# Retention's products with v and the state as three one-pass matmuls of high and low parts

## The diff under test

The three decayed operands of a step lie side by side in one buffer, without double buffering. ScalarE copies them to fp32r (high), and VectorE subtracts (low) in a new piece L at the head of the odd places. The state and v are split in the same way; high v is written by ScalarE straight from the transposed v, into two buffers at the end of another region. Each float32 product becomes three fp32r matmuls. The saves of three tiles of x have a semaphore of their own, and three semaphores of the engines' own order become one.

```diff
 PLACES = [
     [("att", "A", 0), ("ret", "A", 0)],
-    [("att", "N", 0)],
+    [("ret", "L", 0), ("att", "N", 0)],
     [("ret", "B", 0), ("ret", "A", 1), ("ret", "N", 0)],
-    [("att", "B", 0), ("ret", "C", 0)],
+    [("ret", "L", 1), ("att", "B", 0), ("ret", "C", 0)],
     [("ret", "B", 1), ("ret", "A", 2), ("ret", "N", 1), ("att", "C", 0)],
-    [("ret", "C", 1), ("att", "A", 1)],
+    [("ret", "L", 2), ("ret", "C", 1), ("att", "A", 1)],
     [("ret", "B", 2), ("ret", "A", 3), ("ret", "N", 2)],
-    [("ret", "C", 2), ("att", "N", 1)],
+    [("ret", "L", 3), ("ret", "C", 2), ("att", "N", 1)],
     [("att", "B", 1), ("ret", "B", 3), ("ret", "A", 4), ("ret", "N", 3)],
-    [("ret", "C", 3), ("att", "C", 1)],
+    [("ret", "L", 4), ("ret", "C", 3), ("att", "C", 1)],
     [("ret", "B", 4), ("ret", "N", 4), ("v", None, 0)],
     [("ret", "C", 4), ("v", None, 1)],
 ]
...
-        vr = place("vr", [P, 2, RT, RV])
+        v_lo = place("v_lo", [P, 2, RT, RV], F32R)
+        v_end = d_at + slab - RT * RV * 4
+        v_hi = [place("v_hi0", [P, RT, RV], F32R, at=v_end - RT * RV * 4), place("v_hi1", [P, RT, RV], F32R, at=v_end)]
...
-        q_dec = place("q_dec", [P, 2, P])
-        s_dec = place("s_dec", [P, 2, P])
-        k_dec = place("k_dec", [P, 2, P])
+        dec_hi = place("dec_hi", [P, 3, P], F32R)
+        dec = place("dec", [P, 3, P], at=cursor[0])
+        dec_lo = place("dec_lo", [P, 3, P], F32R)
+        q_dec, s_dec, k_dec = (dec[:, n, :] for n in range(3))
...
+        state_lo = place("state_lo", [P, RV], F32R)
...
-                    pe.wait_ge(ret_sd, n + 1 + CREDIT)
-                    pe.wait_ge(ret_kd, n + 1 + CREDIT)
-                    pe.wait_ge(ret_qd, n + 1 + CREDIT)
+                    pe.wait_ge(ret_low, (2 * RT - 1) * r + 2 * c + 1)
                     pe.wait_ge(ret_state, n + CREDIT)
                     pe.wait_ge(ret_norm, n + CREDIT)
                     pe.wait_ge(v_rows, 2 * r + 2)
-                    v = vr[:, slot, c, :] if isinstance(slot, int) else \
-                        vr[:, bass.ds(slot, 1), c, :].rearrange("p a n -> p (a n)")
-                    if c == RT - 1:
-                        pe.wait_ge(state_in_s, 16 * (r + 1))
-                    nc.tensor.matmul(ret_o, s_dec[:, c % 2, :], v, start=True, stop=c == 0)
+                    v = (v_hi[slot][:, c, :], v_lo[:, slot, c, :])
+                    def split_product(dst, j, x, first, last):
+                        w_h, w_l = dec_hi[:, j, :], dec_lo[:, j, :]
+                        nc.tensor.matmul(dst, w_h, x[0], start=first, stop=False)
+                        nc.tensor.matmul(dst, w_h, x[1], start=False, stop=False)
+                        return nc.tensor.matmul(dst, w_l, x[0], start=False, stop=last)
+                    split_product(ret_o, 1, v, True, c == 0)
                     if c > 0:
-                        nc.tensor.matmul(ret_o, q_dec[:, c % 2, :], (state_s if c == RT - 1 else state_p)[:, :],
-                                         start=False, stop=True)
-                    nc.tensor.matmul(ret_dl, k_dec[:, c % 2, :], v, start=True, stop=True).then_inc(ret_B, 1)
+                        split_product(ret_o, 0, (state_hi[:, :], state_lo[:, :]), False, True)
+                    split_product(ret_dl, 2, v, True, True).then_inc(ret_B, 1)
...
+            def v_high(e, h):
+                act.wait_ge(v_t, 2 * h + e + 1)
+                if e == 0:
+                    act.wait_ge(x_saved_v, 16 * 3)
+                    if h > 0:
+                        act.wait_ge(x_saved, 16 * (KD - 3))
+                        act.wait_ge(ret_B, 5 * (h - 1) + CREDIT)
+                dst = v_hi[h % 2][:, :, e * P:(e + 1) * P]
+                nc.scalar.activation(dst[:, 0:RT - 1, :], att[:, 0:512].rearrange("p (r n) -> p r n", n=P), ACT.Copy)
+                nc.scalar.activation(dst[0:DEC, RT - 1, :], att[0:DEC, SEQ:SEQ + P], ACT.Copy).then_inc(v_hi_ready, 1)
             def state_piece(piece, c, r):
+                n = 5 * r + c
+                if piece == "A":
+                    act.wait_ge(ret_sd, n + 1 + CREDIT)
+                    act.wait_ge(ret_kd, n + 1 + CREDIT)
+                    nc.scalar.activation(dec_hi[:, :, :], dec[:, :, :], ACT.Copy).then_inc(ret_high, 1)
+                elif piece == "B" and c < RT - 1:
+                    act.wait_ge(ret_state, n + 1 + CREDIT)
+                    if c == 0 and r == 0:
+                        act.wait_ge(out_done, 16 * 6)
+                    if c == RT - 2:
+                        act.wait_ge(state_in_s, 16 * (r + 1))
+                    nc.scalar.activation(state_hi[:, :], (state_s if c == RT - 2 else state_p)[:, :], ACT.Copy
+                                         ).then_inc(ret_high, 1)
...
-                    dve.wait_ge(ret_B, n + 1 + CREDIT - earlier_use(c))
+                    dve.wait_ge(ret_B, n + CREDIT)
                     q = qr[:, span(slot, 1), c * P:(c + 1) * P].rearrange("p a n -> p (a n)")
-                    nc.vector.tensor_tensor(q_dec[:, c % 2, :], q, tab[:, span(T_QD + P * r, P)], ALU.mult).then_inc(ret_qd, 1)
+                    nc.vector.tensor_tensor(q_dec, q, tab[:, span(T_QD + P * r, P)], ALU.mult)
                     dve.wait_ge(ret_A, n + 1 + CREDIT)
-                    nc.vector.tensor_tensor(s_dec[:, c % 2, :], ret_s, tab[:, span(T_DEC + P * r, P)], ALU.mult).then_inc(ret_sd, 1)
-                    nc.vector.tensor_scalar(k_dec[:, c % 2, :], ret_kt, tab[:, span((T_KDS if c == RT - 1 else T_KD) + r, 1)],
+                    nc.vector.tensor_tensor(s_dec, ret_s, tab[:, span(T_DEC + P * r, P)], ALU.mult).then_inc(ret_sd, 1)
+                    nc.vector.tensor_scalar(k_dec, ret_kt, tab[:, span((T_KDS if c == RT - 1 else T_KD) + r, 1)],
                                             None, ALU.mult).then_inc(ret_kd, 1)
...
+                elif piece == "L":
+                    if c > 0:
+                        dve.wait_ge(ret_high, (2 * RT - 1) * r + 2 * c)
+                        nc.vector.tensor_tensor(state_lo[:, :], (state_s if c == RT - 1 else state_p)[:, :],
+                                                state_hi[:, :].bitcast(F32), ALU.subtract).then_inc(ret_low, 1)
+                    dve.wait_ge(ret_high, (2 * RT - 1) * r + 2 * c + 1)
+                    nc.vector.tensor_tensor(dec_lo[:, :, :], dec[:, :, :], dec_hi[:, :, :].bitcast(F32), ALU.subtract
+                                            ).then_inc(ret_low, 1)
...
-                dst = vr[:, span(slot, 1), :, e * P:(e + 1) * P].rearrange("p a r n -> p (a r) n")
-                nc.vector.tensor_scalar(dst[:, 0:RT - 1, :], att[:, 0:512].rearrange("p (r n) -> p r n", n=P), 1.0, None,
-                                        ALU.mult)
-                nc.vector.tensor_scalar(dst[0:DEC, RT - 1, :], att[0:DEC, SEQ:SEQ + P], 1.0, None,
-                                        ALU.mult).then_inc(v_rows, 1)
+                dve.wait_ge(v_hi_ready, 2 * h + e + 1)
+                if h < 2 and e == 0:
+                    nc.vector.memset(v_hi[h][64:128, RT - 1, :].bitcast(F32), 0.0)
+                high = v_hi[h % 2][:, :, e * P:(e + 1) * P].bitcast(F32)
+                dst = v_lo[:, h % 2, :, e * P:(e + 1) * P]
+                nc.vector.tensor_tensor(dst[:, 0:RT - 1, :], att[:, 0:512].rearrange("p (r n) -> p r n", n=P),
+                                        high[:, 0:RT - 1, :], ALU.subtract)
+                nc.vector.tensor_tensor(dst[0:DEC, RT - 1, :], att[0:DEC, SEQ:SEQ + P], high[0:DEC, RT - 1, :],
+                                        ALU.subtract).then_inc(v_rows, 1)
...
```

More of the change, by code:

```diff
@@ L428, in encoder_layer @@
         ck_row = place("ck_row", [P, P])
+        state_hi = place("state_hi", [P, RV], F32R, at=cursor[0])
         k_row = place("k_row", [P, 2, P])
@@ L565, in encoder_layer @@
         att_t0, att_t1, att_pv, att_out = sem("att_t0"), sem("att_t1"), sem("att_pv"), sem("att_out")
-        ret_kst, ret_qd, ret_A, ret_sd, ret_kd = (
-            sem("ret_kst"), sem("ret_qd"), sem("ret_A"), sem("ret_sd"), sem("ret_kd"))
+        ret_high, ret_low, v_hi_ready = sem("ret_high"), sem("ret_low"), sem("v_hi_ready")
+        x_saved_v = sem("x_saved_v")
+        ret_kst, ret_A, ret_sd, ret_kd = (
+            sem("ret_kst"), sem("ret_A"), sem("ret_sd"), sem("ret_kd"))
         ret_B, ret_state, ret_mom, ret_grstd, ret_norm, ret_C, ret_gated = (
@@ L582, in encoder_layer @@
         tf_sum, tf_hi, tf_lo, wd_added = sem("tf_sum"), sem("tf_hi"), sem("tf_lo"), sem("wd_added")
-        gate_ready, u3_ready, f_ready, f_hi, f_lo = (
-            sem("gate_ready"), sem("u3_ready"), sem("f_ready"), sem("f_hi"), sem("f_lo"))
+        gate_ready, f_ready, f_hi, f_lo = (
+            sem("gate_ready"), sem("f_ready"), sem("f_hi"), sem("f_lo"))
         res_parked, proj_parked, back_in, res_done = sem("res_parked"), sem("proj_parked"), sem("back_in"), sem("res_done")
@@ L589, in encoder_layer @@
```

(29 more changed lines are left out.)

## The program it belongs to

```python
def retention_block(state, q, k, v, log_g):
    ...
    s = jnp.einsum('blhd,bmhd->bhlm', q, k) * decay
    intra = jnp.einsum('bhlm,bmhe->blhe', s, v)
    cross = jnp.einsum('blhd,bhde->blhe', q, state) * jnp.exp(log_g[None, :] * (n[:, None] + 1.0))[None, :, :, None]
    k_dec = jnp.exp(log_g[None, :] * (float(L) - 1.0 - n[:, None]))
    new_state = (jnp.exp(log_g * float(L))[None, :, None, None] * state
                 + jnp.einsum('blhd,blhe,lh->bhde', k, v, k_dec))
    return new_state, intra + cross
```

## Where the time went without the edit

| | before |
|---|---|
| median of three runs | 974.24 us (970.12 to 976.35) |
| the profiled execution | 970.49 us, span 968.7 us |
| granted TensorE clock | 1.00 |
| PE busy | 959.9 us (99%) |
| DVE busy | 624.5 us (64%) |
| ACT busy | 475.8 us (49%) |
| POOL busy | 156.9 us (16%) |
| PE busy from 100 to 320 us | 220.00 us |
| DVE busy from 100 to 320 us | 149.10 us |
| ACT busy from 100 to 320 us | 90.18 us |

### Profiler output for the unedited kernel

How to read it: one execution, slowest core, us unless ns; L and a number is a source line. 1 busy time by engine, 2 the same in 40 slices (tenths; PEclk the granted TensorE clock), 3 DMA queues, 4 the chain that set the end, 5 groups by cost and what they waited for, 6 DMA issues and landing times.

```text
span 968.7 us, 19197 instructions
## 1 busy us (share of the span) xinstructions
PE 959.9 (99%) x7191; PEld 941.3 (97%) x7191; DVE 624.5 (64%) x1278; ACT 475.8 (49%) x920; POOL 156.9 (16%) x223
## 2 busy tenths in 40 slices
PE   8999999999999999999999999999999999999998
PEld 8999999999999999999999999999999999999998
DVE  5554676757666643345548676788778967755772
ACT  5333533434243522222545476776767767744352
POOL 2123212112110000000001202223222322230000
PEclk9999999999999999999999999999999999999999
DMA  8534221222222223245602647867876787776311
GB/s 218 150 114 136 73 61 55 66 77 62 66 71 67 76 77 93 82 125 147 207 22 61 220 129 159 165 137 167 199 167 138 172 179 165 169 225 201 88 51 49
DMA packets 178169, 118.37 MB, mean 122 GB/s; under 512 B 16240, under 2 KB 167184, under 8 KB 177824
## 3 DMA queue, kind: packets, MB, share of 16 engines
q1 hardware_dynamic: 160192, 79.19, 28.8%
q0 software_dynamic: 16000, 36.34, 17.6%
q10 hardware_dynamic: 1888, 1.64, 0.6%
HBM read 86.79 MB, written 10.75 MB: 101 GB/s over the span
## 4 chain that ended last, share of the span: by engine, by line
PE 77%; issue 15%; POOL 5%; DMA 1%; DVE 1%; ACT 0%; POOLq 0%; SPq 0%; DVEq 0%; ACTq 0%
PE acc L793 37%; PE acc L1070 7%; PE acc L1071 7%; PE acc L1072 7%; POOL wlo L2755 5%; PE small L1070 3%; PE small L1072 3%; PE small L1071 3%; PE small L939 1%; PE small L985 1%; PE small L956 1%; PE small L989 1%; PE small L948 1%; PE small L987 1%; PE acc L901 1%
## 5 line engine op out<-in xcount | busy, mean ns | idle before, releaser
L793 PE MATMUL acc<-xh,whi 128*128 128x288 f32 x720 | 158.8, 302 | 0.6 <-DVE xl L1853 0.4
L1280 ACT ACTIVATE whi<-raw 128x1024 fp32r<-128x1024 f32 (+1 forms) x60 | 60.0, 1001 | 196.8 <-PE acc L793 195.8
L793 PE MATMUL acc<-xh,wlo 128*128 128x288 f32 x720 | 153.4, 294 | 0.0
L793 PE MATMUL acc<-xl,whi 128*128 128x288 f32 x720 | 153.4, 294 | 0.0
L793 PEld LDWEIGHTS acc<-xh,whi 128*128 128x128 f32 x720 | 114.0, 188 | 6.3 <-issue 4.7
L793 PEld LDWEIGHTS acc<-xh,wlo 128*128 128x128 f32 x720 | 115.0, 188 | 0.0
L793 PEld LDWEIGHTS acc<-xl,whi 128*128 128x128 f32 x720 | 114.9, 188 | 0.0
L1070 PE MATMUL acc<-yh,whi 128*128 128x288 f32 x380 | 113.2, 298 | 1.1 <-DMA wlo<-raw 1.1
L1072 PE MATMUL acc<-yh,wlo 128*128 128x288 f32 x380 | 112.0, 295 | 0.0
L2755 POOL DMA_DIRECT2D wlo<-raw x81 | 69.9, 863 | 241.5 <-ACT wlo L1508 234.9
L1836 DVE TENSOR_TENSOR wlo<-raw,whi 128x1024 fp32r<-128x1024 f32 (+1 forms) x62 | 71.8, 1158 | 44.3 <-ACT whi L1280 43.4
(11 more groups left out here) (384 smaller groups left out, 2452.5 us busy)
## 6 DMA issues: line engine op xcount, KB each, us to landing
raw<-in_w_in SPq DMA_DIRECT2D x91, 256.0 KB, 3.2
wlo<-raw POOLq DMA_DIRECT2D x57, 256.0 KB, 4.2
raw<-in_w_ffn_gate SPq DMA_DIRECT2D x44, 256.0 KB, 3.4
raw<-in_w_ffn_up SPq DMA_DIRECT2D x44, 256.0 KB, 4.3
raw<-in_w_ffn_down SPq DMA_DIRECT2D x40, 192.0 KB, 3.4
res<-x_scratch POOLq DMA_DIRECT2D x16, 288.0 KB, 4.5
wlo<-raw POOLq DMA_DIRECT2D x24, 192.0 KB, 3.9
raw<-in_w_branch_ret SPq DMA_DIRECT2D x16, 256.0 KB, 3.0
```

Source lines behind the costliest of these rows:

```text
L793: ins = nc.tensor.matmul(acc[:, a, hf, 0:HALF], w[:, s, at:at + P], x(k)[:, hf * HALF:(hf + 1) * HALF], start=first and n == 0 and m == 0, ...
L1280: nc.scalar.activation(whi[:, s, 0:n], raw[:, s, 0:n], ACT.Copy).then_inc(hi_ready, 1)
```

## Timing with the edit

The edit cost 0.74% of the run time.

| | before | after |
|---|---|---|
| median | 971.54 us (6 runs) | 979.67 us (6 runs, 977.43 to 981.42) |
| ratio after to before, of the means | | 1.0074, 95% interval [1.0059, 1.0090] |
| the profiled execution | 970.49 us, span 968.7 us | 979.84 us, span 978.1 us |
| granted TensorE clock | 1.00 | 1.00 |
| PE busy | 959.9 us | 957.6 us |

The kernel became 0.7% slower: TensorE works 2.3 us less in a span that is 9.4 us longer. The 974.24 us from which the forecast was made is the median of three of the six runs before; the median of all six is 971.54 us. The ratios in this text are ratios of the means, so they differ a little from the quotient of the medians.

A forecast was written before the change was run, and what follows sets the result against it. TensorE's instruction stream was taken as the bound. 56 products saving 0.04 to 0.08 us each give 2.2 to 4.5 us, taken as 3.5, with almost no wait: from 974.24 us to 970.7 us, range 965 to 975.

The forecast's parts named there:

- TensorE's instruction stream bounds the stage: Between 100 and 320 us TensorE is busy 220 of 220 us without a named wait, so its saving counts in full.
- the price of the matmuls: In 20 steps with 56 products, three one-pass matmuls replace each float32 product, saving 0.04 to 0.08 us per product.
- The tightest place is the first step of a head: From k_dec ready at 161.2 us, copy and subtraction end near 163.9 us, 1 us before the product at 164.94 us.
- Later steps have a half unit more: After a head's first step, the new low parts have a half unit more time before their products; almost no wait expected.
- the subtraction was priced alone: On VectorE at a head's first step, a subtraction of about 0.6 us follows a ScalarE copy of about 0.5 us.
- The copies of v only change engine in part.: The copies of v were taken as partly moved to another engine; no time was given for them.
- the way to end slower that was named: Low parts pass DVE, ScalarE, DVE before PE; 20 steps each 0.7 us late cost 14 us; slower by over 1%: 0.09.

The follow-up runs named there:

- all of the change's work in a better order: Changed kernel with the second copy of v ahead of the sigmoid, GpSimd's cosine product behind piece L's subtraction, and q's rotation behind the weights' low part: 970.04 us.
- the six other kernels: The follow-up kernels: five edits of the changed kernel and one of the kernel before with VectorE's added subtractions alone; medians 970.04 to 977.96 us.

## Afterwards

### Why the prediction was wrong

The time was forecast as 970.7 us, 965 to 975, within 1%: 3.5 us less than the 974.24 us known then. It was 979.67 us against 971.54 us before, so 8.1 us more. It lies outside the range, on the slower side, though the change is still within 1%.

In what follows the high part of a number is its fp32r copy and the low part what the copy leaves over; the projections of a head are computed in 6 units with the small steps of retention and attention between them, and the stage is the stretch from attention's first scores to the first product of the branches (59 to 328 us in the kernel before).

- Right: that TensorE's instruction stream bounds the stage, so every wait of it counts. PE was busy 220.00 of 220 us between 100 and 320 us before, and 210.45 us after.
- Right: the price of the matmuls. Three one-pass matmuls of 256 columns were put at 0.35 to 0.39 us against 0.43 us for one float32 product, 2.2 to 4.5 us in all. They take 0.35 to 0.36 us, and the pieces around them are 4.0 us shorter in all. With all of the change's work in a better order the kernel took 970.04 us against 972.85 us, ratio 0.9964: that saving, less 1.2 us of short gaps.
- Wrong, and the step that failed: the waits of TensorE were put at almost nothing. "The tightest place is the first step of a head ... Later steps have a half unit more ... I expect almost no wait." The slack was measured only for the path of the new low part itself, from the scaled k over ScalarE and VectorE to its product. The low parts of the operands do arrive in time, and no wait of TensorE names them, though at the first step they have 0.28 us to spare (168.39 to 168.67 us) and not the 1 us of the prediction; in the kernel before, the later steps of that head had 1.4 to 3.5 us more than the first between the scaled k and its product, where a half unit is some 3.3 us. What came late is the other work behind them in VectorE's queue, the low part of the projections' weights (three waits, 2.4 us) and the normalised rows (three waits, 3.2 us). Before the change the first was ready 0.14 us ahead of its use and the second 0.64 us.
- Wrong: the subtraction was priced alone, at about 0.6 us. It takes 0.55 us alone, but 1.47 and 1.78 us beside a GpSimd product, in just those two stretches. With GpSimd's product held back behind it, it took 0.55 us everywhere and the three waits for the normalised rows were gone.
- Wrong: "The copies of v only change engine in part." The copy moved from VectorE, where it ended 2.1 us ahead of the next scores, behind a 1.28 us table load and a 0.69 us sigmoid in ScalarE's queue, and VectorE's subtraction has to follow it: four waits, 4.0 us. With that copy alone moved ahead of the sigmoid the kernel took 975.80 us.
- Half right: the way to end slower that was named, a low part that comes late because its chain passes two engines behind their other work. That happened to v, four times, and not to the operands of the 20 steps; the price (984.7 us) was too large, and the other six waits are for work that was there before.

The main cause of the outcome: ten waits of TensorE in the stage, 9.6 us of idle time by the profile, against some 4 us saved. Counted from the start of one matmul to the start of the next, the same ten places are 11.3 us longer than where nothing waits, and the pieces with the new products are 4.2 us shorter; the difference is the 7.1 us by which the stage grew. Six of the waits come from VectorE's added work, in part because GpSimd's product stretches it: put into the old kernel alone, with float32 products and no handover, this work brings six waits (3.9 us) at the same places and makes the kernel 0.55% slower (977.94 us against 971.78 us). Four come from the place of one ScalarE copy. With the copy ahead of the sigmoid and the subtractions left out but for 8 columns, the kernel is faster than before, 971.36 us against 972.85 us, ratio 0.9979.

The stage accounts for 7.1 us of the 9.4 us between the two profiled spans. Of the rest 2.2 us lie behind it, in code that the change does not touch, and 0.2 us ahead of it. Behind the stage the profile of the kernel before has 640.5 us, the changed kernel's 642.6 us and those of the six other kernels 641.4 to 643.3 us. The medians are 8.1 us apart, so part of it is the spread of single executions, and nothing here tells the rest.

### What to carry to other kernels

An engine that is 64% busy can have almost no slack in a stretch, 0.14 us here: before work is added to its queue, look at what stands behind the new instruction there, and at how long before its use that result is ready, not only at whether the new result comes in time. A copy that moves to ScalarE takes the place in that queue where it is written, table loads and all. When VectorE and GpSimd both work from SBUF, price a new VectorE instruction by the GpSimd instruction that will run beside it.

### What the runs showed of the hardware

VectorE and GpSimd keep each other waiting in some pairs of instructions, and the later one then waits for the other's end. GpSimd's product started at 185.03 us and ended at 186.56 us; the subtraction of 384 columns recorded from 185.20 us ended at 186.98 us, 0.42 us behind it. A subtraction of 8 columns took 0.16 us alone and 1.08 us beside such a product, from 110.09 us to 111.17 us, where the product ended at 111.16 us; so the loss is the other's remaining time, not a share of bandwidth. The four scalings of the probabilities, with one large input, went from 1.14 us to 2.23 us beside a product as well. It goes the other way too: in the kernel with subtractions of 8 columns VectorE's 1.21 us low part of the weights started first, and GpSimd's product took 1.94 us in place of 1.43.

```profile
174.61 1.21 DVE L1871 TENSOR_TENSOR wlo<-raw,whi 128x1024 fp32r<-128x1024 f32 x1
175.17 1.94 POOL L2737 TENSOR_TENSOR gr<-zt,tb 128x576 f32<-128x576 f32 x1 [3.69 <-ACT tb L1388]
```

The Trainium skill ("SBUF — State Buffer", SBUF: two separate sides) describes this as an exclusive lock on a port pair that VectorE and GpSimd share: a VectorE instruction with two SBUF inputs and a GpSimd instruction that reads SBUF take it in turns, and the one that starts first keeps it to its end. The traces here agree in both directions, with the numbers above.

Three one-pass matmuls of 256 columns cost 0.35 to 0.36 us and one float32 product of the same size 0.43 to 0.44 us, at a granted clock of 1.00 in both profiles.
